# A diffusion layer's first stage: modulation columns in five chunks of 2, 2, 4, 4 and 4 feature tiles

**Trace summary.** One profiled execution on the slowest core, in us unless ns is written; L12 is line 12 of the kernel. 1 busy time (PEld: TensorE's weight loads), 2 busy tenths in 40 slices (PEclk: granted clock), 3 DMA queues, 4 the chain that ended last, 5 costly groups with the idle time before them and its releaser, 6 DMA issues.

```text
span 2432.8 us, 36838 instructions
## 1 busy us (share of the span) xinstructions
PE 2386.3 (98%) x14001; PEld 2086.9 (86%) x14001; DVE 1876.4 (77%) x2310; ACT 1021.3 (42%) x1340; POOL 190.5 (8%) x82
## 2 busy tenths in 40 slices
PE   6999999999999999999999999999999999999997
PEld 3689888888888888887899999999998888888886
DVE  4356557777777468676889898989888988989998
ACT  4244322222233223224665656565664334344434
POOL 0100230000000244442000000000000000000000
PEclk9999999999999999999999999999999999999999
DMA  9945543333333674675365656564679888997883
GB/s 390 371 130 162 179 170 118 110 119 112 106 110 113 211 238 153 204 240 207 120 241 193 236 181 240 184 242 173 230 273 372 307 315 310 366 349 275 317 299 149
DMA packets 185677, 536.13 MB, mean 220 GB/s; under 512 B 13376, under 2 KB 13648, under 8 KB 178896
## 3 DMA queue, kind: packets, MB, share of 16 engines
q1 hardware_dynamic: 185120, 533.88, 61.6%
q10 hardware_dynamic: 432, 0.54, 0.1%
HBM read 467.26 MB, written 67.12 MB: 220 GB/s over the span
## 4 chain that ended last, share of the span: by engine, by line
PE 75%; DVE 13%; DMA 5%; issue 4%; ACT 2%; SPq 0%; DVEq 0%; ACTq 0%
PE banks L2006 8%; PE banks L2008 8%; PE banks L2007 8%; PE banks L2466 7%; PE banks L2467 7%; PE banks L2468 7%; DMA raw<-in_w_stream 4%; DVE w_lo L1612 4%; PE banks L2022 4%; PE banks L2024 4%; PE banks L2023 4%; PE banks L2420 3%; PE banks L2422 3%; PE banks L2421 3%; PE banks L2148 2%
## 5 line engine op out<-in xcount | busy, mean ns | idle before, releaser
L914 ACT ACTIVATE w_hi<-raw 128x1024 fp32r<-128x1024 f32 x420 | 441.4, 1058 | 537.1 <-PE banks L2468 237.6
L1612 DVE TENSOR_TENSOR w_lo<-raw,w_hi 128x1024 fp32r<-128x1024 f32 x422 | 507.9, 1218 | 70.7 <-ACT w_hi L914 69.2
L618 ACT ACTIVATE w_hi<-raw 128x1024 fp32r<-128x1024 f32 x184 | 194.9, 1059 | 701.4 <-PE banks L2008 468.4
L2466 PE MATMUL banks<-w_hi,hid 128*128 128x512 f32 x840 | 327.1, 389 | 0.6 <-DVE y L1664 0.6
L2468 PE MATMUL banks<-w_hi,hid 128*128 128x512 f32 x840 | 326.8, 389 | 0.0
L2467 PE MATMUL banks<-w_lo,hid 128*128 128x512 f32 x840 | 326.8, 389 | 0.0
L2006 PE MATMUL banks<-h_hi,w_hi 128*128 128x512 f32 x704 | 282.8, 402 | 0.0
L2008 PE MATMUL banks<-h_hi,w_lo 128*128 128x512 f32 x704 | 274.6, 390 | 0.0
L2007 PE MATMUL banks<-h_lo,w_hi 128*128 128x512 f32 x704 | 274.4, 390 | 0.0
L2420 PE MATMUL banks<-h_hi,w_hi 128*128 128x256 f32 x960 | 271.8, 283 | 0.2 <-DVE w_lo L1612 0.2
L2421 PE MATMUL banks<-h_lo,w_hi 128*128 128x256 f32 x960 | 271.7, 283 | 0.0
(11 more groups left out here) (320 smaller groups left out, 4648.1 us busy)
## 6 DMA issues: line engine op xcount, KB each, us to landing
raw<-in_w_stream SPq DMA_DIRECT2D x440, 512.0 KB, 4.6
hid<-hid_kept SPq DMA_DIRECT2D x111, 1024.0 KB, 6.8
ada_w<-in_w_ada SPq DMA_DIRECT2D x176, 512.0 KB, 4.9
hid_kept<-half SPq DMA_DIRECT2D x32, 1792.0 KB, 6.7
ada_w<-in_w_ada SPq DMA_DIRECT2D x32, 256.0 KB, 5.1
x_tok<-in_x SPq DMA_DIRECT2D x4, 1024.0 KB, 10.0
x_res<-in_x SPq DMA_DIRECT2D x4, 1024.0 KB, 7.1
x_kept<-x_res SPq DMA_DIRECT2D x4, 1024.0 KB, 9.5
```

The costliest lines, as they stand in the source:

```text
L618: act.activation(w_hi[:, r % 2], raw[:, r], ACT.Copy).then_inc(hi_done, 1)
L914: act.activation(operand_w(par, i)[0], raw_of(o), ACT.Copy).then_inc(hi_done, 1)
L1612: dve.tensor_tensor(lo, raw_of(OPERAND[i // 2] + i % 2), hi.bitcast(F32), ALU.subtract).then_inc(lo2_done, 1)
L2466: pe.matmul(dst, xh, wh[:, ws_], start=start, stop=False, skip_group_check=True)
```

**Timings so far.**

- median of 3 runs: 2431.5 us (2431.15 to 2434.41)
- profiled execution: 2434.55 us
- its span, first to last instruction: 2432.8 us
- busy PE, DVE, ACT, POOL: 98%, 77%, 42%, 8%
- mean granted TensorE clock: 0.996
- the first 60 us: 23.4 MB moved, mean 390 GB/s

**Task.**

```
sh1, sc1, g1, sh2, sc2, g2 = split(silu(c) @ w_ada + b_ada, 6)      # the same with c_ctx for the context
h_lat = rms_norm(x, norm1_gain)   * (1 + sc1)  + sh1
h_ctx = rms_norm(ctx, norm1_gain) * (1 + csc1) + csh1
lat, cx = h_lat @ w_in, h_ctx @ w_in        # then a token mixer, an output projection and an MLP
```

**Modification.** The chunks become five, of 2, 2, 4, 4 and 4 feature tiles (`CHUNK_TILES`). A row block of the first two chunks has 2 x 256 columns (256 KB in rows of 1 KB) and stays one DMA into one of the same eight buffers, of which it fills half; there are 80 row blocks instead of 64. A quad of these chunks has the same eight matmuls over 256 columns. A chunk of two tiles is followed by one unit (after row block 7) instead of two, so that units keep their places with the feature tiles. In the loop over parts, a chunk of two tiles has a quad of the next chunk before each of its four parts, and the pick before the last of them. On ACT, unit 1 is rounded after the first modulated tiles, and no longer before. On PE, quad(0,0) moves before the transposes of token tile 3, and quad(0,1) before those of token tile 5.

```diff
-CHUNKS = 4
+CHUNK_TILES = ((0, 2), (2, 2), (4, 4), (8, 4), (12, 4))
+CHUNKS = len(CHUNK_TILES)
...
-                j, k = n // KT, n % KT
+                (first, tiles), k = CHUNK_TILES[n // KT], n % KT
                 if n >= 8:
                     sp.wait_ge(ada1_used, (n - 8) // 4 + 1)
-                src = w_ada[k * P:(k + 1) * P, 0:4096].rearrange("p (s c) -> p s c", s=2)[:, :, 512 * j:512 * (j + 1)]
-                sp.dma_start(ada1_w[:, n % 8], src).then_inc(ada1_landed[n % 8], 16)
+                src = w_ada[k * P:(k + 1) * P, 0:4096].rearrange("p (s c) -> p s c", s=2)[:, :, P * first:P * (first + tiles)]
+                sp.dma_start(ada1_w[:, n % 8, :, 0:P * tiles], src).then_inc(ada1_landed[n % 8], 16)
...
-                    if k in (7, 11):
-                        load_unit(j // 2, 2 * j % 4 + (k - 7) // 4, j < 2)
+                    if k in (7, 11)[:tiles // 2]:
+                        u = first // 2 + (k - 7) // 4
+                        load_unit(u // 4, u % 4, u < 4)
...
-            hi_unit(0, 1, True)
...
-            for j in range(CHUNKS):
-                if j:
-                    hi_unit(j // 2, 2 * j % 4)
-                act.wait_ge(mod1_step, j + 1)
-                in_act(j, 0)
-                if j:
-                    hi_unit(j // 2, 2 * j % 4 + 1)
-                in_act(j, 1)
+            for j, (first, tiles) in enumerate(CHUNK_TILES):
+                for u in range(first // 2, (first + tiles) // 2):
+                    if u:
+                        hi_unit(u // 4, u % 4, True)
+                    act.wait_ge(mod1_step, j + 1)
+                    in_act(u)
...
-                        mm = pe.matmul(bank[6][32 * a:32 * a + 32, :], cs_wide[:, k], ada1_w[:, n % 8, g], start=(k < 2), stop=(k >= KT - 2))
+                        mm = pe.matmul(bank[6][32 * a:32 * a + 32, 0:cols], cs_wide[:, k], ada1_w[:, n % 8, g, 0:cols], start=(k < 2), stop=(k >= KT - 2))
...
-                if t == TT:
-                    ada1_quad(0, 0)
+                if t in (TT - 1, TT + 1):
+                    ada1_quad(0, (t - TT + 1) // 2)
...
-            for i in range(1, 4):
+            for i in range(2, 4):
                 ada1_quad(0, i)
             ada1_pick(0)
...
-            for j in range(CHUNKS):
-                for g in range(8):
-                    kt = 4 * j + g // 2
+            for j, (first, tiles) in enumerate(CHUNK_TILES):
+                for g in range(2 * tiles):
+                    kt = first + g // 2
                     if j < CHUNKS - 1:
-                        if g % 2 == 0:
-                            ada1_quad(j + 1, g // 2)
-                        if g == 7:
+                        if 2 * g % tiles == 0:
+                            ada1_quad(j + 1, 2 * g // tiles)
+                        if g == 2 * tiles - 1:
                             ada1_pick(j + 1)
```

More of the change, by code:

```diff
@@ L641, in _, with in_act @@
             hi_unit(0, 0, True)
-            hi_unit(0, 1, True)
-            def in_act(j, i):
-                for kt in range(4 * j + 2 * i, 4 * j + 2 * i + 2):
+            def in_act(u):
+                for kt in (2 * u, 2 * u + 1):
                     if kt == 0:
@@ L1103, in modulation @@
             def modulation(j):
-                ks = slice(4 * j, 4 * j + 4)
+                first, tiles = CHUNK_TILES[j]
+                ks = slice(first, first + tiles)
                 dve.wait_ge(ada1_used, 4 * j + 4)
-                dve.tensor_copy(ada1_row[:], bank[6][:]).then_inc(ada1_rows, 1)
+                dve.tensor_copy(ada1_row[:, 0:P * tiles], bank[6][:, 0:P * tiles]).then_inc(ada1_rows, 1)
                 dve.wait_ge(ada1_cols, j + 1)
@@ L1110, in modulation @@
                     dve.wait_ge(b1_ready, 1)
-                sums = bank[7][:, 16 * j:16 * j + 16].rearrange("p (i s c) -> p s i c", s=2, c=2)
-                bias = B1_COL.rearrange("p (s k) -> p s k", s=2)[:, :, ks].unsqueeze(3).to_broadcast([P, 2, 4, 2])
+                sums = bank[7][:, 4 * first:4 * (first + tiles)].rearrange("p (i s c) -> p s i c", s=2, c=2)
+                bias = B1_COL.rearrange("p (s k) -> p s k", s=2)[:, :, ks].unsqueeze(3).to_broadcast([P, 2, tiles, 2])
                 dve.tensor_tensor(mod1[:, :, ks], sums, bias, ALU.add).then_inc(mod1_ready, 1)
                 dve.wait_ge(mod1_ready, j + 1)
-                dve.tensor_tensor(mod1[:, 1, ks], mod1[:, 1, ks], N1_COL[:, ks].unsqueeze(2).to_broadcast([P, 4, 2]), ALU.mult).then_inc(mod1_step, 1)
+                dve.tensor_tensor(mod1[:, 1, ks], mod1[:, 1, ks], N1_COL[:, ks].unsqueeze(2).to_broadcast([P, tiles, 2]), ALU.mult).then_inc(mod1_step, 1)
                 dve.wait_ge(mod1_step, j + 1)
@@ L1131, in _ @@
                 modulation(j)
-                for m in range(8 * j, 8 * j + 8):
+                first, tiles = CHUNK_TILES[j]
+                for m in range(2 * first, 2 * (first + tiles)):
                     in_dve(m)
@@ L1960, in ada1_quad @@
             def ada1_quad(j, i):
+                cols = P * CHUNK_TILES[j][1]
                 if i == 0 and j:
@@ L1989, in ada1_pick @@
                 pe.wait_ge(ada1_rows, j + 1)
-                for i in range(4):
-                    mm = pe.matmul(bank[7][:, 16 * j + 4 * i:16 * j + 4 * i + 4], ada1_row[:, i * P:(i + 1) * P],
+                first, tiles = CHUNK_TILES[j]
+                for i in range(tiles):
+                    mm = pe.matmul(bank[7][:, 4 * (first + i):4 * (first + i + 1)], ada1_row[:, i * P:(i + 1) * P],
                                    pick[:].rearrange("p s c -> p (s c)"), start=True, stop=True)
                 mm.then_inc(ada1_cols, 1)
-            for i in range(1, 4):
+            for i in range(2, 4):
                 ada1_quad(0, i)
```

**Forecast.** TensorE was taken to bound the kernel, busy 98%, with transfers leading up to about 67 us. +2.7 us at T and +0.1 for 1 KB rows made +2.8: 2431.5 + 2.8 = 2434.3 us, range 2429.5 to 2441.

**After the run.** Change in run time: +0.29%.

| | before | after |
|---|---|---|
| median of 10 runs | 2432.28 us | 2439.76 us (2435.47 to 2442.73) |
| ratio after/before | | 1.0029, 95% interval 1.002 to 1.0037 |
| profiled execution, its span | 2434.55, 2432.8 us | 2442.73, 2441.2 us |

The kernel became slower by 0.29%, 7.5 us of median, where +2.8 us was forecast (2431.5 + 2.8). The time lies within the range and on the right side of the kernel before, the size is not right: it was put at a change that can't be told from none, and it can. The profiled execution is the slowest of the ten, so its +8.2 us stands a little above the median's.

A forecast was written before the change was run, and what follows sets the result against it.

The forecast's parts named there:

- The likeliest case: Whole kernel: a change of +0.5 to +4.8 us, 2432.0 to 2436.3 us, chance 0.68.
- Rival 3: Row blocks 0 to 31: 1 KB pieces cost more than estimated, +5 us at 300 GB/s, +10 at 250; chance 0.13.
- rival 4: Opening: wider gaps, from refills of 2.1 us and half-column quads at the full 1.85 us; about +6 us, chance 0.09.
- the walk: Opening, step by step through quads, landings and refills: first part near 40.3 us, T at 77.5, +2.7 us.
- T: Moment when part(3,1) is done and tiles 4 to 7 are picked; 74.8 us before, its shift taken as the time's change.
- What must be moved by T: Opening transfers: 25.81 MB belong to T whatever the chunk cuts, so the earlier first part cannot pull them in.
- Rival 1: Opening: the first part's 10 us lead is kept, giving 2421.5 us; chance 0.04.
- Placement of the quads: Before token tile 3 and the last: quad(0,0) at 22.4, quad(0,1) at 28.9 us, leaving a 3.2 us queue gap.
- Pieces of 1 KB: Blocks 0 to 31: estimated 385 GB/s, 0.15 us per four blocks, adding 0.1 us to the sum.
- The gaps: Opening DMA queue: empty for 3.2, 0.6, 0.2, 0.9 and 0.5 us, 5.4 us in all, before chunk 2.
- the prediction's sum: Opening: T without gaps 72.1 us, that is -2.7; with gaps +2.7, plus 0.1 for small pieces, +2.8 us.
- the clock is no rival: TensorE's waits in the opening: granted clock expected to stay 1.00, as between 35 and 50 us before; no cost.

The follow-up runs named there:

- e6_fill_short: Changed kernel plus short idle-time matmuls (fills, 0.23 us each) in PE's waits from 31 to 41 us; ratio 1.0031 to the kernel before.
- e4_1kb_pieces: Kernel before, with its first 32 row blocks each loaded by two DMAs in 1 KB pieces into the same full-size buffers; ratio 1.0006.
- e7_half_fill: Changed kernel with sixteen half-size buffers and short idle-time matmuls in PE's waits; ratio 0.9997 to the kernel before, median 2433.07 us.
- e10_fill_again: Changed kernel with the short idle-time matmuls in PE's waits, timed once more; 2438.3 us, ratio 1.0023 to the kernel before.
- e1_half_buffers: Changed kernel with small-chunk row blocks in sixteen half-size buffers in the same memory; 2436.78 us, ratio 1.0017 to the kernel before.

**Why the prediction was right in kind and wrong in size.**

**The whole: owed in part to a wide range.** The likeliest case (+0.5 to +4.8 us, chance 0.68) did not come; what came is a change clear of noise on the slower side, which had 0.22. The time lies in the range because that was drawn to take in most of rivals 3 and 4, and not because the walk had it.

**T as the measure: right.** +8.1 at T, +8.15 at the last pick, +8.4 in the span; PE was full behind T, and no stall came or went.

**What must be moved by T: right.** 25.82 MB had moved by 76 us, and the quad took the last block at 77.91. The first part came 9.7 us sooner (predicted 10; the tokens themselves were 1.6 us earlier in this execution, ACT's first sum at 6.39 for 7.98), and nothing of it was left: the quads of chunk 2 took 3.6 to 4.2 us each for 1.85, some 8 us of waiting in all (predicted 7). Rival 1 is out.

**Placement of the quads: right.** Quad(0,1) lay in the pause ahead of the last token tile (27.15, with the transposes at 28.44), and the gap it leaves from 28 us was seen: the rate from 30 to 33 us is 248 GB/s.

**Pieces of 1 KB: right.** 384 GB/s measured in a full queue, 385 estimated from pieces of 8 and 2 KB (the prediction's own 43 ns a piece make 381, which leaves its sum as it is). The rule of the Trainium skill (DMA: Bandwidth & Descriptors, Why small descriptors are slow) gave an estimate of 388, and the trace agrees. Rival 3, which took the most of the chance on the slower side, is out; a loss of its size (+5 to +10) came by another cause.

**The gaps: the term that failed.** The walk had gaps of 5.4 us; the bytes came 10.0 us late (76 for 66). Put into the prediction's sum, -2.7 + 10.0 gives +7.3, close to the +8.1 measured; the sum stood, the term was too small. Where: the walk had 13.7 MB by 40 us, 17.2 by 50, 21.2 by 60 and 25.3 by 70; measured are 13.50, 16.02, 19.28 and 23.38. At 0.406 MB/us that is behind the walk by 0.5 us at 40, 2.9 at 50, and 4.7 at 60 and 70. So up to 40 us the walk holds, and most of the miss arose between 40 and 60 us, by two steps.

First, 2.4 us from 40 to 50: the prediction said that the clock is no rival, since before it had stayed at 1.00 through a stretch of short bursts. It fell, part(0,0) took 4.1 us for the 2.2 assumed, quad(1,1) 1.5 for 1.05, and quad(1,2) ended at 49.65 where the walk had 46.5. Each quad frees the buffers for the next request: SP issued blocks 28 to 31 at 46.45, three microseconds late, and the window from 45 to 48 us moved at 125 GB/s. A slow part that would have cost 2 us of PE time cost queue time, because the stock was 2.1 MB. This is rival 4, requests that come late, with another cause than the one named there: half quads at 1.00 took 1.07 us, near the 1.05 assumed.

Second, 1.8 us from 50 to 60: the walk let the queue run at 406 GB/s from the first block of chunk 2 on. It moved 276 from 51 to 54 and 322 from 54 to 57, though SP had issued eight full blocks by 56. In the second profile of the changed kernel the same stretch ran at 377 and 400, and with sixteen half buffers and fills at 408 and 351. What holds the rate down there in this execution isn't settled; it stands right behind the gap of 45 to 48 us.

The clock is not the whole of this term. In e6_fill_short, with the clock at 1.00 throughout, the bytes were behind the walk by 0.7 us at 40, 1.7 at 50 and 2.0 at 60 (13.42, 16.51 and 20.38 MB), T was 80.2, and the median lies 7.0 us above the kernel before. So the walk's gaps were too small even for its own clock, and what took the loss away beside the fills was the stock: sixteen buffers in place of eight. Neither the buffers alone (+4.5 us) nor the fills alone (+5.4 and +7.0) did.

The clock's part in the time stays open between 0 and some 3 us for the changed kernel. With many buffers the fills are worth 4.3 us of median, of which the profiles show 0.9 us in the opening.

**What to carry to other kernels.**

Cutting the first chunk of a stream lets the consumer start sooner, but where the transfers lead, a later point of the stage keeps its time: count the bytes that both versions must have moved by the first moment at which the consumer is full, and compare those. If a smaller piece goes into the same number of buffers, the bytes under way shrink with it, and every delay of the consumer then empties the queue: cut the buffers with the pieces. An engine that waits in short bursts can find its clock lowered, as here to 0.50 in one profile, and its work behind that then comes late for the queue that it feeds.

**What the runs showed of the hardware that was not expected.**

TensorE's granted clock fell to 0.50 between 36 and 45 us after 1.51 us of work in 3 us, while the kernel before, with 1.37 of 3 us busy from 39 to 42 and 2.0 to 2.5 around it, kept 1.00 in its profile; in e4_1kb_pieces, with nearly that pattern, it was 0.53 from 48 to 51. A window of before, and the one of e4_1kb_pieces:

```profile
39.00:42.00 3.00, 1.37 (x6) 0.29 (x8) 0.00 (x0) 1.06 (x1) 1.77 (x1) 1.00 1.05 408
...
48.00:51.00 3.00, 3.00 (x16) 1.37 (x17) 1.64 (x5) 1.66 (x3) 0.00 (x0) 0.53 1.09 383
```

One profile at 1.00 does not say that the clock stays there. It stayed at 1.00 through that stretch in the three kernels with short fills, 3.2 to 3.7 us of them in all (14 or 16 of 0.23 us), and in a fourth with longer ones. In two of these profiles it fell later, behind the waits of chunk 2: to 0.81 from 70 to 75 us in e7_half_fill, to 0.71 from 80 to 85 in e10_fill_again.

A queue that carries requests for half blocks one group of four at a time moved 248 to 330 GB/s (27 to 45 us, the changed kernel), where the same pieces moved 380 to 401 with more of them under way (27 to 51 us, e1_half_buffers).
